# Keeping the row that VectorE dots with in PSUM, and moving the transposes of other tiles to the score banks

## The edit

The two banks `pT` become `hP` and hold the h rows of the tile being dotted. ScalarE copies them there at the first place of each tile (`rows_to_dot`), after the last dot of the tile before; the dot reads `hP` in place of `hb`. Transposes of tile 0 still use these banks, as no dot has begun then; those of all other tiles go to `pS`, or to `pM` for the projection. The waits that guarded `pT` are replaced by waits that guard `pS` and `pM`. In a group of two tiles the transposes of the first tile's h come after the second tile's first half of the output.

```diff
@@ def output_stages(g):
-        out += [("ox", t, 0, 2, 0.0, 1.3), after[0], ("os", t, 0, 1, 0.0, 0.0), ("on", t, 0, 1, 0.0, 3.0), after[1],
-                ("oh", t, 0, 0, 0.0, 1.4), ("ht", t, 0, 1, 3.2, 0.0), ("hv", t, 0, 1, 0.0, 0.0)]
-    return [s for s in out if s]
+        out += [("ox", t, 0, 2, 0.0, 1.3)] + turn
+        out += [after[0], ("os", t, 0, 1, 0.0, 0.0), ("on", t, 0, 1, 0.0, 3.0), after[1], ("oh", t, 0, 0, 0.0, 1.4)]
+
+        turn = [("ht", t, 0, 1, 3.2, 0.0), ("hv", t, 0, 1, 0.0, 0.0)]
+    return [s for s in out + turn if s]
...
@@ def pick_line(self, e):
             elif e == "ACT":
+                if pick_u(p) is not None and pick_u(p)[0] == "f" and pick_u(p)[1] % P == 0:
+                    out.append(("hset", p, 1.2))
...
-            return pM[:, :] if GROUP_OF[t] == EARLY else pT[:, 512 * i:512 * i + 512]
+            return pM[:, :] if GROUP_OF[t] else hP[:, 512 * i:512 * i + 512]
+
+        def turns_of(t):
+
+            return hP if t == 0 else pS
...
@@ scores of a head
                     need(pe, o_x2, seen["ox"])
+                    need(pe, n_T, seen["ng"])
+                    need(pe, h_T, seen["hv"])
...
@@ transposes of a head's probabilities
                 for k in range(blocks_of(t)):
-                    pe.transpose(pT[:, k * P:(k + 1) * P], S[:, k * P:(k + 1) * P], idn[:, :])
+                    pe.transpose(pS[:, k * P:(k + 1) * P], S[:, k * P:(k + 1) * P], idn[:, :])
...
@@ transposes of h
                 need(pe, h_T, OI[t])
+                need(pe, o_x2, seen["ox"])
                 for k in range(KD):
-                    m = pe.transpose(pT[:, k * P:k * P + R], h_of(t)[:, k * P:(k + 1) * P], idn[0:R, 0:R])
+                    m = pe.transpose(turns_of(t)[:, k * P:k * P + R], h_of(t)[:, k * P:(k + 1) * P], idn[0:R, 0:R])
...
+            def rows_to_dot(p):
+
+                t = tile_of(pick_u(p))
+                act.wait_ge(o_h, OI[t] + 1)
+                act.wait_ge(h_T, 1)
+                need(act, u_used, p)
+                copy(hP[:, :], hb[:, t % ROWS, :]).then_inc(h_set, 1)
...
             def dot(p):
...
-                dve.tensor_tensor_reduce(row, row, hb[:, t % ROWS, :], 1.0, 0.0, ALU.mult, ALU.add,
+                if u[1] % P == 0:
+                    dve.wait_ge(h_set, OI[t] + 1)
+                dve.tensor_tensor_reduce(row, row, hP[:, :], 1.0, 0.0, ALU.mult, ALU.add,
                                          dots[:, section % 2, j:j + 1]).then_inc(u_used, 1)
```

More of the change, by code:

```diff
@@ L153, in output_stages @@
     first = [[("o", t, 0, 0, 7.0, 0.0), ("o", t, 1, 0, 7.0, 0.0)] for t in GROUPS[g]]
-    out = list(first[0])
+    out, turn = list(first[0]), []
     for i, t in enumerate(GROUPS[g]):
         after = first[i + 1] if i + 1 < len(first) else [None, None]
-        out += [("ox", t, 0, 2, 0.0, 1.3), after[0], ("os", t, 0, 1, 0.0, 0.0), ("on", t, 0, 1, 0.0, 3.0), after[1],
-                ("oh", t, 0, 0, 0.0, 1.4), ("ht", t, 0, 1, 3.2, 0.0), ("hv", t, 0, 1, 0.0, 0.0)]
-    return [s for s in out if s]
+        out += [("ox", t, 0, 2, 0.0, 1.3)] + turn
+        out += [after[0], ("os", t, 0, 1, 0.0, 0.0), ("on", t, 0, 1, 0.0, 3.0), after[1], ("oh", t, 0, 0, 0.0, 1.4)]
+        turn = [("ht", t, 0, 1, 3.2, 0.0), ("hv", t, 0, 1, 0.0, 0.0)]
+    return [s for s in out + turn if s]
 def ranking_stages(g):
@@ L372, in inputs_of @@
     if kind == "z":
-        return at("xg", b, 0) + last("ze") + ([] if early else last("sm") + last("ox"))
+        return at("xg", b, 0) + last("ze") + ([] if early else last("sm") + last("ox") + last("hv") + last("ng"))
     if kind == "ze":
@@ L376, in inputs_of @@
     if kind == "zt":
-        if early:
-            return at("ze", a, b) + last("zv")
-        return at("ze", a, b) + items("zv", 2) + last("pe") + last("hv") + last("ng")
+        if GROUP_OF[b]:
+            return at("ze", a, b) + last("zv") + ([] if early else last("vo"))
+        return at("ze", a, b) + items("zv", 2)
     if kind == "zv":
@@ L382, in inputs_of @@
     if kind == "s":
-        return (last("zv") + last("ze") if b == 0 else []) + items("sm", two) + items("vo", two) + last("ox")
+        return (last("zv") + last("ze") + last("ng") + last("hv") if b == 0 else []) + items("sm", two) + items("vo", two) + last("ox")
     if kind == "sm":
@@ L416, in inputs_of @@
         "ng": last("nt"), "o": last("ng") + last("ox") + last("sm"), "ox": last("o"), "os": last("ox") + last("nt"),
-        "on": last("os"), "oh": last("on"), "ht": last("oh") + last("ng") + last("hv"), "hv": last("ht"),
-        "sin": last("v") + last("oh") + last("n3"), "ssc": last("smul") + last("sm"), "ssm": last("ssc"), "sse": last("ssm"),
+        "on": last("os"), "oh": last("on"), "ht": at("oh", a, 0) + last("ox") + last("ng") + last("hv"), "hv": last("ht"),
+        "sin": last("v") + last("oh") + last("n3"), "ssc": last("smul") + last("sm") + last("ng"), "ssm": last("ssc"), "sse": last("ssm"),
         "ssd": last("sse"), "spr": last("ssd") + last("ng"), "spe": last("spr"), "spv": last("spe"), "sod": last("spv"),
@@ L619, in ready_pick @@
             kind, p, _ = self.picks[e][self.pick[e]]
+            if kind == "hset":
+                t = tile_of(pick_u(p))
+                rows = (AT["oh" if t else "hv", t, 0], 0)
+                if rows not in self.part_end or p and ("dot", p - 1) not in self.ends:
+                    return None
+                return max(self.part_end[rows] + HOP, self.ends["dot", p - 1] if p else 0.0)
             if kind == "dot":
-                return self.landed.get(("u", p))
+                first = p - pick_u(p)[1] % P if pick_u(p)[0] == "f" else 0
+                if ("u", p) not in self.landed or ("hset", first) not in self.ends:
+                    return None
+                return max(self.landed["u", p], self.ends["hset", first])
             if kind == "arg":
@@ L986, in turned_at @@
             i = ZT[c, t] % 2
-            return pM[:, :] if GROUP_OF[t] == EARLY else pT[:, 512 * i:512 * i + 512]
+            return pM[:, :] if GROUP_OF[t] else hP[:, 512 * i:512 * i + 512]
+        def turns_of(t):
+            return hP if t == 0 else pS
         def values_of(t, a):
             c = 512 * (a % 2) + 256
-            return pT[:, c:c + 128] if t == 0 else pM[:, 0:128]
+            return hP[:, c:c + 128] if t == 0 else pM[:, 0:128]
         def queries_of(t):
@@ L1035, in build @@
         pS = pb("pS", [P, D])
-        pT = pb("pT", [P, D])
+        hP = pb("hP", [P, D])
         pM = pb("pM", [P, 512])
@@ L1089, in build @@
         h_T = sem("h_T")
+        h_set = sem("h_set")
         q_mm = sem("q_mm")
@@ L1512, in z_transposes @@
                 pe.wait_ge(z_rope, ROPED[c, t] + 1)
-                if GROUP_OF[t] == EARLY:
+                if GROUP_OF[t]:
                     need(pe, zt_ev, i)
+                    if GROUP_OF[t] != EARLY:
+                        need(pe, a_o, seen["vo"])
                 else:
                     need(pe, zt_ev, i - 1)
-                    need(pe, h_T, seen["hv"])
-                    need(pe, a_te, seen["pe"])
-                    need(pe, n_T, seen["ng"])
                 src, out = zbuf_of(c, t), turned_at(c, t)
@@ L1562, in prob_transposes @@
                     need(pe, a_o, A - 1)
-                    pe.transpose(pT[:, 512 * par:512 * par + P], S[:, 640 * par:640 * par + P], idn[:, :])
-                    pe.transpose(pT[:, 512 * par + P:512 * par + 2 * P], S[:, 640 * par + 256:640 * par + 384],
+                    pe.transpose(hP[:, 512 * par:512 * par + P], S[:, 640 * par:640 * par + P], idn[:, :])
+                    pe.transpose(hP[:, 512 * par + P:512 * par + 2 * P], S[:, 640 * par + 256:640 * par + 384],
                                  idn[:, :]).then_inc(a_t, 1)
@@ L1596, in norm_transposes @@
                 for k in range(KD):
-                    m = pe.transpose(pT[:, k * P:k * P + R], S[0:R, k * P:(k + 1) * P], idn[0:R, 0:R])
+                    m = pe.transpose(turns_of(t)[:, k * P:k * P + R], S[0:R, k * P:(k + 1) * P], idn[0:R, 0:R])
                 m.then_inc(n_t, 1)
@@ L1604, in out_projection @@
                     pe.wait_ge(wt_in[b], 16 * (j + 1))
-                pe.wait_ge(n_T, OI[t] + 1)
+                pe.wait_ge(n_T, seen["ng"])
                 need(pe, o_x2, OI[t])
@@ L1659, in sample_probs @@
                 i64 = idn[0:64, 0:64]
[L1660 to L1664, removed]
+                pe.transpose(pS[:, 0:64], s_pB[0:64, 0:P], i64)
+                pe.transpose(pS[:, 64:128], s_pB[0:64, P:2 * P], i64)
+                pe.transpose(pS[:, 128:192], s_pA[0:64, 0:P], i64)
+                pe.transpose(pS[0:8, 192:256], s_pB[0:64, 256:264], i64)
+                pe.transpose(pS[0:8, 256:320], s_pA[0:64, P:136], i64).then_inc(s_bT, 1)
             def sample_pv(r):
@@ L1681, in sample_fold @@
                 for half in range(2):
-                    m = pe.matmul(pT[0:8, half * 512:(half + 1) * 512], tok8[:, :],
```

(23 more changed lines are left out.)

## What the kernel has to compute

```python
def peer_ffn(h, w_q, sub_keys, u, v):
    ...
        q = (hc @ w_q).reshape(PEER_CHUNK, PEER_HEADS, 2, PEER_QDIM // 2)
        sc = jnp.einsum('chpd,hpkd->chpk', q, sub_keys).astype(jnp.float32)
        s1, i1 = lax.top_k(sc[:, :, 0], PEER_TOPK)
        s2, i2 = lax.top_k(sc[:, :, 1], PEER_TOPK)
        ...
        top_s, pos = lax.top_k(cand, PEER_TOPK)
        eid = jnp.take_along_axis(cid, pos, axis=-1)
        gate = jax.nn.softmax(top_s, axis=-1)
        act = jax.nn.gelu(jnp.einsum('cd,chkd->chk', hc, u[eid]).astype(jnp.float32))
        return jnp.einsum('chk,chkd->cd', (gate * act).astype(v.dtype), v[eid])
```

## Baseline

| | |
|---|---|
| time, median of 3 runs | 3430.95 us (3414.36 to 3451.71) |
| the profiled execution | 3445.81 us, its span 3444.0 us |
| TensorE matmul busy | 2511.6 us (73%) |
| VectorE busy | 2608.1 us (76%) |
| GpSimd busy | 2331.2 us (68%) |
| ScalarE busy | 606.0 us (18%) |
| moved by DMA | 1257.85 MB, mean 365 GB/s |
| dots on VectorE (L2316) | 1024, 1236.1 us |
| weighings on VectorE (L2354) | 395, 507.4 us |
| weighings on TensorE (L1703) | 2516 matmuls recorded, 1391.5 us |
| mean granted TensorE clock | 0.845 of full speed |

### One profiled run, no edit

How to read it: one execution, slowest core, us unless ns; L and a number is a source line. 1 busy time by engine, 2 the same in 40 slices (tenths; PEclk the granted TensorE clock), 3 DMA queues, 4 the chain that set the end, 5 groups by cost and what they waited for, 6 DMA issues and landing times.

```text
span 3444.0 us, 29857 instructions
## 1 busy us (share of the span) xinstructions
PE 2511.6 (73%) x7158; PEld 1282.5 (37%) x7158; DVE 2608.1 (76%) x6416; ACT 606.0 (18%) x1795; POOL 2331.2 (68%) x2076
## 2 busy tenths in 40 slices
PE   7967757887776789877766778977766635766655
PEld 4444435444433444434333443434332211333221
DVE  2277888897878888888877878888866688888754
ACT  1222221112222211221222111112121001111110
POOL 0046665676776776777777777777777677777775
PEclk9978868998976889998887899989888867888887
DMA  7979998999999999999999999999999999999997
GB/s 287 336 274 382 378 340 311 389 394 345 355 359 330 392 402 413 390 382 367 361 364 354 351 394 411 385 375 370 363 337 395 395 375 383 401 395 362 351 368 293
DMA packets 334308, 1257.85 MB, mean 365 GB/s; under 512 B 40736, under 2 KB 43640, under 8 KB 321696
## 3 DMA queue, kind: packets, MB, share of 16 engines
q0 software_dynamic: 298368, 1086.46, 82.9%
q1 hardware_dynamic: 35768, 169.50, 13.0%
HBM read 1247.04 MB, written 43.37 MB: 375 GB/s over the span
## 4 chain that ended last, share of the span: by engine, by line
POOL 25%; PE 19%; issue 17%; DVE 16%; DMA 13%; DVEq 5%; another core or an unknown queue 3%; ACT 1%; SPq 1%; ACTq 0%; POOLq 0%
POOL u_ring L1429 13%; POOL v_ring L1434 12%; DMA v_ring<-in_peer_v,idx 8%; PE acc L1703 8%; DVE u_ring L2316 5%; DVE accs L2354 3%; DMA u_ring<-in_peer_u,idx 3%; PE pS L1491 2%; PE pS L1610 2%; PE pA L1633 2%; DVEq L2353 2%; PE acc L1491 1%; DMA o_all<-in_cache_swa 1%; PE pS L1543 1%
## 5 line engine op out<-in xcount | busy, mean ns | idle before, releaser
L1703 PE MATMUL acc<-v_ring,diag 128*128 128x512 f32 x2516 | 1391.5, 696 | 497.3 <-DMA v_ring<-in_peer_v,idx 324.4
L1429 POOL DMA_INDIRECT u_ring<-in_peer_u,idx x1024 | 1153.6, 1127 | 668.3 <-issue 303.6
L1434 POOL DMA_INDIRECT v_ring<-in_peer_v,idx x1024 | 1151.4, 1124 | 414.9 <-issue 285.1
L2316 DVE CUSTOM_DVE_ANT_0 u_ring<-u_ring,hb 128x1024 f32<-128x1024 f32 x1024 | 1236.1, 1221 | 217.8 <-DMA u_ring<-in_peer_u,idx 184.3
L1703 PEld LDWEIGHTS acc<-v_ring,diag 128*128 128x128 f32 x2516 | 518.9, 220 | 1206.2 <-issue 1086.4
L2354 DVE SCALAR_TENSOR_TENSOR accs<-v_ring,wv,accs 128x1024 f32<-128x1024 f32 x395 | 507.4, 1285 | 79.4 <-DMA v_ring<-in_peer_v,idx 30.4
L1944 ACT ACTIVATE diag<-idn,wv 128x128 f32<-128x128 f32 x629 | 234.6, 396 | 888.5 <-PE acc L1703 590.1
L1633 PE MATMUL pA<-T,wbuf 128*128 128x256 f32 (+2 forms) x1280 | 264.2, 364 | 26.5 <-issue 15.1
L1633 PEld LDWEIGHTS pA<-T,wbuf 128*128 128x128 f32 x1280 | 225.0, 208 | 81.7 <-issue 56.1
L1491 PE MATMUL pS<-wbuf,T 128*128 128x512 f32 (+1 forms) x424 | 177.3, 563 | 0.0
L1610 PE MATMUL pS<-wbuf,T 128*128 128x512 f32 (+1 forms) x288 | 137.7, 640 | 17.3 <-issue 11.3
(11 more groups left out here) (271 smaller groups left out, 2073.2 us busy)
## 6 DMA issues: line engine op xcount, KB each, us to landing
wbuf<-in_w_q SPq DMA_DIRECT2D x40, 1024.0 KB
out_dil_s<-in_cache_dil SPq DMA_DIRECT2D x8, 4092.0 KB
wbuf<-in_w_in SPq DMA_DIRECT2D x26, 1024.0 KB
wbuf<-in_w_out SPq DMA_DIRECT2D x20, 1024.0 KB
u_ring<-in_peer_u,idx POOLq DMA_INDIRECT x1024
v_ring<-in_peer_v,idx POOLq DMA_INDIRECT x1024
T<-in_xT_all SPq DMA_DIRECT2D x8, 512.0 KB, 13.4
accs<-in_x_all SPq DMA_DIRECT2D x8, 512.0 KB
```

What stands on the lines that cost most here:

```text
L1429: pool.indirect_dma_start(u_ring[:, entry % RU, :], None, table, bass.IndirectOffsetOnAxis(rows, 0))\
L1434: pool.indirect_dma_start(v_ring[:, entry % RV, :], None, peer_v, bass.IndirectOffsetOnAxis(rows, 0))\
L1703: m = pe.matmul(acc[0:R, half * 512:(half + 1) * 512], w, v_ring[:, entry % RV, half * 512:(half + 1) * 512], start=first, stop=last, skip ...
L2316: dve.tensor_tensor_reduce(row, row, hb[:, t % ROWS, :], 1.0, 0.0, ALU.mult, ALU.add, dots[:, section % 2, j:j + 1]).then_inc(u_used, 1)
```

## Expected

The prediction took GpSimd's gather issues and the DMA transfers as two close limits of the place pipeline. It summed 3431 - 105 (gain) + 16 (copies of h) to about 3342 us, range 3240 to 3440.

## On the chip

The edit cost 1.8% of the run time.

The changed kernel takes 3494.24 us (median of 10 runs, 3480.19 to 3500.85), the kernel before 3428.92 us in the same comparison (10 runs). The ratio is 1.0182, 95% interval 1.0152 to 1.0211: **1.8% slower**. The profiled execution took 3502.56 us, its span is 3500.4 us.

The account below looks back on a forecast made before the run.

Parts of the forecast that it names:

- 105 us of gain: In the place pipeline: the part of GpSimd's 256 us saving expected to show in the time, 3431 - 105 + 16.
- 16 us for copies: Eight copies of h by ScalarE, each between two dots, about 2 us of stall each: 16 us added.
- the dot would stop holding GpSimd up: With h in PSUM, 1,024 of 1,419 long two-input operations stop delaying GpSimd's index read; mean issue about 1.00 us.
- the dot would keep its length: VectorE's dot stays as long: a 128x1024 sum with one input in PSUM took 1,218 ns.
- 256 were forecast: GpSimd's gather issues: 2,048 x 0.125 = 256 us less, of which not all shows.
- one of two limits: In the place pipeline: GpSimd's issue pairs, 2.85 us beside 3.12 us a place, lie close to the DMA transfers' limit.
- the transfers give back 100 to 200 us: DMA transfers in the place pipeline: they were to give back perhaps 100 to 200 us.
- the transfers would go at their best rate: 1,258 MB at the best slices' 400 to 413 GB/s need about 3,050 to 3,150 us, plus a 170 us start.
- the 311 that was read: Lower end of the DMA rate, 311 to 413 GB/s, read for slices with engines at 90% or more.
- shared banks and their waits cost little: Waits of the transposes for the score banks cost little, as each head already goes in series.
- The named way to the other side: Transfers already full, nothing won; copies and shared banks delay ranking and dots: 3470 us; slower had chance 0.10.

Follow-up runs that it names:

- a third order of the changed kernel's work: The changed kernel with the planner's list of stage needs (`inputs_of`) put back to that before, moving 231 weighings to another engine: 3476.12 us, ratio 1.0128.

## Looking back

### Why the prediction was wrong

The prediction was 3342 us, 105 us of gain less 16 us for copies; measured were 3494.24 us against 3428.92 us, 1.8% slower, outside the range.

**The main cause.** The loss has two halves, each shown by a run of its own: one that changes the order alone and one that puts back the operand alone. Why the operand costs is open. The order in which the program's planner laid the same work on the engines costs 0.8%: with that order alone, on the old banks and with the old dot, the kernel took 3461.26 us against 3431.81 us (ratio 1.0080, 1.0035 to 1.0125). And reading h from PSUM, meant to help, costs another 0.9 points: the changed kernel with this one operand back in SBUF took 3462.77 us (ratio 1.0089, 1.0054 to 1.0123), with it in PSUM 1.0182 (1.0152 to 1.0211). Banks, waits and copies of h together account for the 0.09 points between the first two figures, nothing that shows. The price of the operand was measured on the new order only.

**That the dot would stop holding GpSimd up: right.** Gather issues went from 1127 and 1124 ns to 1026 and 1001 ns; 1.00 us was forecast. It is the operand: with it back in SBUF they were 1121 and 1127 ns. The page "SBUF — State Buffer" of the Trainium skill, section "Who interferes with whom", says that a VectorE instruction with two SBUF inputs contends with a GpSimd instruction that reads SBUF, and one with at most one SBUF input does not. The trace agrees: gathers that began while a dot ran took 1.44 us in the mean before and 0.94 us after, and those that begin during a weighing, which still has two inputs in SBUF, take 1.31 us.

**That the dot would keep its length: right.** 1221 ns before, 1215 ns after, on each of 1,024.

**That 231 us less on GpSimd (256 were forecast) would give back about 105 us: wrong, the step that failed.** The prediction set a pair of issues, 2.85 us, beside the 3.12 us that a place takes, read from this that GpSimd is one of two limits, and let the transfers give back 100 to 200 us of its saving; 105 us was taken from that span and not worked out. The pair of issues did fall, to about 2 x 1.32 = 2.65 us where no buffer was waited for, and the place rose to 3.17 us. Each gather also needs a buffer that VectorE or TensorE hands back. Comparing the two kernels that differ in the operand alone, GpSimd saves 228 us of work, and its waits for the dots grew from 207.6 to 355.6 us, those for TensorE's weighing from 81.4 to 166.9 us, those the profile can't name from 24.3 to 74.4 us: 284 us. These figures tell where the saving went; that they are more than the 228 us only restates that the kernel is longer. On the other side VectorE waited less for u rows (192.2 to 84.5 us), but its total idle time rose from 853 to 906 us, as it stood more before attention heads whose scores were late; the two largest such groups went from 72 to 116 us. The lists are in order, so a landed row is of no use to a VectorE whose next entry is such a head. That the transfers would go at their best rate more of the time didn't happen: the same bytes took longer, and the mean fell from 365 to 359 GB/s. (In the slices of the kernel before with the DMA engines at 90% or more the lowest rate is 330 GB/s, not the 311 that was read; the 311 stands in a slice below 90%. The forecast doesn't hang on it.)

**That shared banks and their waits cost little, and the copies 16 us: not contradicted.** VectorE waited 6.7 us for the copies. The step from the order alone to order, banks and copies is 0.09 points, 3 us, but its interval is some 19 us to either side, so 16 us is not ruled out.

**What the sum left out: the new order.** The diff changes what the planner takes each stage to need and moves the transposes of h, and the same work comes out in another order, with 122 weighings on another engine. The prediction priced the waits and not this. With the move of the output stages alone, which gives yet another order with 154 weighings moved, the kernel was 0.4% slower (1.0038, 1.0001 to 1.0075); with a third order of the changed kernel's work 0.5 points faster than with its own (3476.12 us, 1.0128, 1.0087 to 1.0170, which overlaps the 1.0152 to 1.0211 of its own). Only the order as a whole is shown to cost; how it divides is not.

**The named way to the other side came nearer, for another reason.** It had 3470 us by full transfers and by delays at copies and banks. The transfers weren't full, and banks and copies cost nothing that shows.

**Why the operand in PSUM is a loss and not just no gain: open.** Two readings lost ground. One is that VectorE's reading of PSUM costs by itself: a sum of a row in SBUF and one of h in PSUM, put in place of the dot, came to 1.0069 and 1.0063; that was tried with a sum and not with the dot. The other is that too many gathers are in flight: one less on each ring gave 1.0239, on another chip than the 1.0182. That the higher speed of the issues costs stays untested. A memset of 0.12 us ahead of each gather was meant to take that speed away. It made GpSimd as busy as before (2349.8 us), and the ratio was 1.0291, on that other chip too. But it fell into the 0.30 us between two gathers: with no wait for a buffer one gather began 1.328 us after the other, against 1.324 us without the memset and 1.436 us with the dot in SBUF. Against a cost of the freed GpSimd as such speaks that a product of the row with h in SBUF, which holds GpSimd up, took 3459.85 us and the two sums, which don't, 3458.62 and 3460.67 us. So the 0.9 points are shown for the full dot and for nothing simpler.

What goes along with a free GpSimd is that TensorE's signals come late. Signals more than 1 us behind the last matmul of their semaphore sum to 548 to 617 us in four of the five kernels in which the dot (or the product) holds GpSimd up, and to 828 us in the fifth; in all six in which it doesn't, to 881 to 1155 us, wherever VectorE reads. One such case, from the chain of waits of the changed kernel (start, us, what):

```profile
1878.93 23.20 another core or an unknown queue
...
1902.16 0.53 ACT o_all L1776 x2
1902.69 0.14 issue
1902.82 3.32 PE pS L1564 x4
1906.14 0.87 PE pM L1571 x4
...
1907.14 1.09 DVE S L2112
```

and TensorE's timeline ahead of it:

```profile
1884.36 1.67 PE L1607 MATMUL pM<-VB,PT 128*128 128x64 f32 x14
1885.87 0.61 PE L1609 MATMUL pM<-vA,PT 128*128 128x64 f32 x4
1902.82 3.32 PE L1564 MATMUL pS<-KTB,qT 64*128 64x512 f32 x4 [16.34 <-ACT o_all L1776]
```

TensorE's last matmul of a head ended at 1886.5 us, and the semaphore that tells ScalarE of it changed at 1902.14 us. ScalarE, TensorE and VectorE stood still, while GpSimd went on until 1898.6 us. But these 15.7 us are not a part of the loss as they stand. With the dot back in SBUF the same stage of the next head had its last matmul end at 1890.1 us and its signal at 1901.6 us, 11.5 us late. TensorE's and VectorE's lines of that kernel:

```profile
1902.31 3.32 PE L1564 MATMUL pS<-KTB,qT 64*128 64x512 f32 x4 [10.46 <-ACT o_all L1776]
1906.63 1.09 DVE L2112 CUSTOM_DVE_ANT_0 S<-pS,maskB 128x896 f32<-128x896 f32 x1 [12.48 <-PE pM L1571]
```

That the late signals make the loss is not shown, and one comparison speaks against it: on one chip the product in SBUF has 560 us of them and the sums 1013 and 1028 us, and their times lie within 2.1 us. Those three have 84 us less work on VectorE than the dot, which may hide it. TensorE's granted clock is lower as well, 0.831 in the changed kernel against 0.844 with the dot back in SBUF; no run separates that from TensorE's longer stands.

### What to carry to other kernels

An engine that is occupied nine tenths of the time doesn't set the pace if each of its steps also waits for a buffer: before pricing a saving on it, ask who hands the buffers back, and whether that engine's list is in order and blocked by other work. Where a planner lays out the program, a change in its inputs is a change of its own; run the new order with the old code before crediting or blaming the idea. Try the one operand alone, both ways. And when an engine is slowed on purpose, read in the trace that its steps do follow each other more slowly: a busy time that grows doesn't say so.

### What the runs showed of the hardware that was not expected

- TensorE's completion signals can arrive long after its last recorded matmul, whose end is modelled: 15.7 us in one case, 123 cases over 1 us in the kernel before, 218 in the changed one. Of these, 30 and 74 come within 0.2 us behind another late one. In the same traces the median signal of VectorE and ScalarE comes 0.01 us after the instruction. During the cases of over 4 us the DMA engines move 386 GB/s (before) and 394 GB/s (after) in the mean, against 370 and 364 GB/s between the first and the last dot; with the dot back in SBUF it is 375 against 368 GB/s. What holds them was not found.
- Moving one operand of the dot to PSUM raised the sum of these delays from 575 to 986 us, with the same order and the same work on VectorE and TensorE.
- A memset of 128x8 on GpSimd (0.12 us) between two gathers cost no time there: it fits into the 0.30 us that pass between them anyway (1.328 us from one gather to the next with it, 1.324 us without).
- A gather that begins while VectorE works on two inputs in SBUF takes longer, 1.44 us in the mean beside a dot, against 0.94 us beside a dot with one input in PSUM.
- A sum over 1,024 fp32 columns takes VectorE as long from PSUM (1216 ns) as from SBUF (1211 ns), and so did the dot with one input there (1215 ns against 1220 ns).
